# Two phase seams of a GLA and mLSTM block: a barrier left out, a clearing left out, three token tiles loaded earlier

**Profiler page.** How to read it: one execution, slowest core, us unless ns; L and a number is a source line. 1 busy time by engine, 2 the same in 40 slices (tenths; PEclk the granted TensorE clock), 3 DMA queues, 4 the chain that set the end, 5 groups by cost and what they waited for, 6 DMA issues and landing times. The chain is left out here.

```text
span 1904.8 us, 36507 instructions; the slowest of 8 cores (1864.3 to 1904.8 us)
## 1 busy us (share of the span) xinstructions
PE 1665.0 (87%) x12246; PEld 1048.0 (55%) x12246; DVE 947.6 (50%) x1787; ACT 718.9 (38%) x1573; POOL 554.7 (29%) x529
## 2 busy tenths in 40 slices
PE   8389889999478669889888858999999999999998
PEld 3156556777244446666555537878873444444443
DVE  1247776777355456666587841453553232322313
ACT  0145445675266534444366642233222121121211
POOL 4057864666377400121354520011011000000000
PEclk9769999999799889989899979999999999999999
DMA  9746885888789699997644339584479030300201
GB/s 251 143 141 193 227 194 134 206 230 183 173 190 213 123 107 155 160 178 144 150 97 117 114 78 241 111 209 121 106 210 316 3 111 1 89 22 12 78 1 67
DMA packets 260443, 266.49 MB, mean 140 GB/s; under 512 B 181041, under 2 KB 189233, under 8 KB 259524
## 3 DMA queue, kind: packets, MB, share of 16 engines
q1 hardware_dynamic: 242596, 215.16, 43.9%
q0 software_dynamic: 17664, 49.00, 16.7%
HBM read 198.42 MB, written 89.95 MB: 151 GB/s over the span
## 5 line engine op out<-in xcount | busy, mean ns | idle before, releaser
L1937 DVE TENSOR_TENSOR sb_ws<-sb_ws,ps 128x512 bf16<-128x512 f32 x88 | 60.3, 688 | 215.2 <-PE ps L1820 213.4
L1820 PE MATMUL ps<-sb_u2T,sb_big 128*128 128x512 bf16 x768 | 166.4, 379 | 0.0
L1865 ACT ACTIVATE sb_ws<-ps 128x512 f32<-128x512 f32 x88 | 52.1, 597 | 220.2 <-PE ps L1820 217.5
L1774 PE MATMUL ps<-sb_uT,sb_big 128*128 128x256 bf16 x1024 | 115.2, 275 | 20.7 <-PEq L78 17.3
L1178 PE MATMUL ps<-sb_big,sb_uc 128*128 128x512 bf16 x544 | 122.4, 379 | 4.9 <-DVE sb_macc L1432 4.3
L1820 PEld LDWEIGHTS ps<-sb_u2T,sb_big 128*128 128x128 bf16 x768 | 75.2, 98 | 90.6
L1963 POOL TENSOR_TENSOR sb_ws<-sb_ws 128x1024 bf16<-128x1024 f32 x16 | 37.6, 2350 | 292.7 <-DVE sb_ws L1901 292.7
L1774 PEld LDWEIGHTS ps<-sb_uT,sb_big 128*128 128x128 bf16 x1024 | 101.1, 99 | 35.0 <-issue 21.0
L1831 PE MATMUL ps<-sb_wb,sb_ws 128*128 128x512 bf16 x512 | 115.7, 379 | 4.6 <-DVE sb_ws L1937 4.6
L392 POOL TENSOR_TENSOR sb_u<-sb_xt,sb_big 128x1024 bf16<-128x1024 f32 x34 | 80.1, 2355 | 129.5 <-DVE sb_xt L727 129.5
L1820 PE MATMUL ps<-sb_u2T,sb_wfa 128*128 128x512 bf16 x448 | 100.6, 387 | 4.3 <-DVE sb_ws L1890 4.1
(11 more groups left out here) (256 smaller groups left out, 3706.9 us busy)
## 6 DMA issues: line engine op xcount, KB each, us to landing
sb_xs<-x SPq DMA_DIRECT2D x32, 512.0 KB, 5.4
wfi_bf<-w_ffn_in POOLq DMA_DIRECT2D x16, 704.0 KB, 15.5
sb_big<-w_in POOLq DMA_DIRECT2D x40, 256.0 KB, 10.8
u_scr<-sb_u SPq DMA_DIRECT2D x34, 256.0 KB, 3.3
sb_wa<-w_ada SPq DMA_DIRECT2D x16, 512.0 KB, 19.8
sb_uc<-w_ada SPq DMA_DIRECT2D x16, 512.0 KB, 4.5
sb_uTo<-w_ada POOLq DMA_DIRECT2D x16, 512.0 KB, 5.5
st_scr<-sb_stash SPq DMA_DIRECT2D x16, 512.0 KB, 4.2
```

The costliest lines, as they stand in the source:

```text
L1774: mm = pe.matmul(pb[:, cc * 256:(cc + 1) * 256], lhsT=w_[:, kc, c + cc * 128:c + cc * 128 + 128], rhs=rhs[:, kc, :], start=(kc == 0), stop ...
L1820: mm = pe.matmul(pb[:, :], lhsT=w_[:, kc, c:c + 128], rhs=u2T[q % 2][:, kc, :], start=(kc == 0), stop=(kc == 7))
L1865: act.activation(out=sa[n % 2], in_=ps[bk["fa"][n]][:, :], func=AF.Silu).then_inc(s["sa"], 1)
L1937: dve.tensor_tensor(out=hT[:, f, :], in0=sa[n % 2], in1=ps[bk["fb"][n]][:, :], op=ALU.mult).then_inc(s["hT"], 1)
```

**Starting point.**

- time, median of 3 runs: 1908.65 us (1899.31 to 2072.75)
- profiled execution: 1905.87 us, span of the slowest core (7) 1904.8 us
- spans of the eight cores: 1864.3 to 1904.8 us
- PE busy: 1665.0 us, 87% of the span
- DVE / ACT / POOL busy: 50% / 38% / 29%
- granted TensorE clock, core 7: 0.949

**Computes.**

```python
u   = modulate(rms_norm(x,   g1), sh1,  sc1)      # 4096 latent tokens, width 1024
u_c = modulate(rms_norm(ctx, g1), sh1c, sc1c)     # 256 context tokens; sh, sc = silu(c) @ w_ada + b_ada
p   = split(u @ w_in)
y_gla = head_rms_norm(bidirectional_gla(p, u_c)) * silu(p[3])       # row-major order
y_m   = head_rms_norm(bidirectional_mlstm(p, u_c)) * sigmoid(p[8])  # column-major order
gate_gla, gate_m = split(sigmoid(p[10]))
x = x + g1m * ((gate_gla * (y_gla @ w_br_gla) + gate_m * (y_m @ w_br_mlstm)) @ w_out)
x = x + g2m * swiglu(modulate(rms_norm(x, g2), sh2, sc2), w_ffn_in, w_ffn_out)
out = rms_norm(x, final_g)
```

**Modification.** The seam between adaLN and GLA keeps one barrier and loses the clearing and the second barrier. The buffers xs and their semaphores are allocated outside both phases, and SyncE requests GLA's first three token tiles at the end of its adaLN queue. The seam between mLSTM and the tail has no barrier: SyncE, TensorE and ScalarE wait on mLSTM's semaphores for what they reuse.

```diff
@@ ada_phase, on_sp
+                for i, src in enumerate((ctx_d[128:256, :], ctx_d[0:128, :], x_d[T - 128:T, :])):
+                    sp.dma_start(out=xs[i][:], in_=src).then_inc(s_x[i], 16)
@@ gla_phase, on_sp
                         if i >= 3:
                             sp.wait_ge(s["t"], i - 2)
-                        src = ctx_d[ti * 128:(ti + 1) * 128, :] if ti < 2 else x_d[(ti - 2) * 128:(ti - 1) * 128, :]
-                        sp.dma_start(out=xs[i % 3][:], in_=src).then_inc(s_x[i % 3], 16)
+                            sp.dma_start(out=xs[i % 3][:], in_=x_d[(ti - 2) * 128:(ti - 1) * 128, :]).then_inc(s_x[i % 3], 16)
@@ mlstm_phase
+            return s, s_wgt, s_wc
@@ tail, on_sp
+                sp.wait_ge(mls["y"], 16)
+                sp.wait_ge(s_wc, 16 * N_CAST)
                 loads(0)
@@ tail, on_pe
+                for n, cnt in (("hf", 16), ("hs", 16), ("r0", 16), ("G", 32)):
+                    pe.wait_ge(mls[n], cnt)
+                pe.wait_ge(s_wgt, 128)
                 for g in range(NA):
@@ tail, on_act
+                act.wait_ge(mls["y"], 16)
                 for g in range(NA):
@@ build
+                    xs = [alloc(stg, "xs%d" % i, [128, D], F32) for i in range(3)]
+                    s_x = [psem("g_x_in%d" % i) for i in range(3)]
                     with ExitStack() as st:
-                        ada_phase(st, SHSC, w, wg, wup, sccs, s_gw)
-                    phase_end()
+                        ada_phase(st, SHSC, w, wg, wup, sccs, s_gw, xs, s_x)
+                    nc.all_engine_barrier()
...
-                    mlstm_phase(st, wm, s_wkvq, wmo, s_u, s_gl, uT0, s_uT, sccs, uc, gl_m)
-                phase_end()
+                    last = mlstm_phase(st, wm, s_wkvq, wmo, s_u, s_gl, uT0, s_uT, sccs, uc, gl_m)
             with ExitStack() as st:
-                tail(st, wm, wmo, uT0, s_uT)
+                tail(st, wm, wmo, uT0, s_uT, *last)
```

More of the change, by code:

```diff
@@ L96, in build, with ada_phase @@
         flat = lambda t: t[:].rearrange("p a b -> p (a b)")
-        def ada_phase(st, SHSC, w, wg, wup, sccs, s_gw):
+        def ada_phase(st, SHSC, w, wg, wup, sccs, s_gw, xs, s_x):
             SHb, SCb = [SHSC[:, 0, :], SHSC[:, 1, :]], [SHSC[:, 2, :], SHSC[:, 3, :]]
@@ L175, in ada_phase, with gla_phase @@
             on_sp(); on_pool(); on_act(); on_pe(); on_dve()
-        def gla_phase(st, SHSC, w, wg, wup, s_gw, sccs, wG, uT0, wm, s_wkvq, uc, s_u, gl_m, s_gl):
-            xs = [alloc(st, "xs%d" % i, [128, D], F32) for i in range(3)]
+        def gla_phase(st, SHSC, w, wg, wup, s_gw, xs, s_x, sccs, wG, uT0, wm, s_wkvq, uc, s_u, gl_m, s_gl):
             xt = [alloc(st, "xt%d" % i, [128, D], F32) for i in range(2)]
@@ L232, in gla_phase @@
             s = {n: sem("g_" + n) for n in names}
-            s_x = [sem("g_x_in%d" % i) for i in range(3)]
             s_uT = [sem("g_uT_in%d" % i) for i in range(3)]
@@ L1589, in mlstm_phase, with tail @@
             on_sp(); on_pool(); on_pe(); on_act(); on_dve()
-        def tail(st, wm, wmo, uT0, s_uT):
+            return s, s_wgt, s_wc
+        def tail(st, wm, wmo, uT0, s_uT, mls, s_wgt, s_wc):
             wb2 = alloc(st, "wb2", [128, 8, 2048], BF16)
@@ L1645, in tail @@
             NA, NB_, NF = 8, 4, 22
+            N_CAST = 38
             def wfi_of(f):
@@ L1999, in build @@
                     wup = alloc(stg, "wup", [33, 2, 512], F32)
+                    xs = [alloc(stg, "xs%d" % i, [128, D], F32) for i in range(3)]
+                    s_x = [psem("g_x_in%d" % i) for i in range(3)]
                     with ExitStack() as st:
-                        ada_phase(st, SHSC, w, wg, wup, sccs, s_gw)
-                    phase_end()
+                        ada_phase(st, SHSC, w, wg, wup, sccs, s_gw, xs, s_x)
+                    nc.all_engine_barrier()
                     with ExitStack() as st:
-                        gla_phase(st, SHSC, w, wg, wup, s_gw, sccs, wG, uT0, wm, s_wkvq, uc, s_u, gl_m, s_gl)
+                        gla_phase(st, SHSC, w, wg, wup, s_gw, xs, s_x, sccs, wG, uT0, wm, s_wkvq, uc, s_u, gl_m, s_gl)
                     phase_end()
                 with ExitStack() as st:
-                    mlstm_phase(st, wm, s_wkvq, wmo, s_u, s_gl, uT0, s_uT, sccs, uc, gl_m)
-                phase_end()
+                    last = mlstm_phase(st, wm, s_wkvq, wmo, s_u, s_gl, uT0, s_uT, sccs, uc, gl_m)
             with ExitStack() as st:
-                tail(st, wm, wmo, uT0, s_uT)
+                tail(st, wm, wmo, uT0, s_uT, *last)
     return nc
```

**Forecast.** The prediction took both seams to be bounded by transfers rather than by TensorE. 12 us at the first plus 1 at the second made 13 off, against 1908.65 (other undisturbed run 1899.31): 1893 us likeliest, range 1882 to 1904.

**After the run.** The edit saved 1.3% of the run time.

| first timing | before | changed |
|---|---|---|
| runs, slowest core | 1899.31 to 1908.65 us, median 1903.58 (5) | 1875.07, 1878.32, 1878.73 us |
| ratio of the two | | 0.9868, 95% interval [0.9828, 0.9907] |
| profiled execution | 1905.87 us | 1878.73 us |
| spans of its eight cores | 1864.3 to 1904.8 us, mean 1884.2 | 1857.8 to 1877.4 us, mean 1868.0 |

Two things stand in the table: the mean core ended 16 us earlier, and the spread of the cores shrank from 40 to 20 us.

A forecast was written before the change was run, and what follows sets the result against it.

The forecast's parts named there:

- The wait for the first tile falls away: adaLN to GLA: with tiles already in SBUF, ScalarE starts as the barrier opens; 10.6 us fall away.
- The barrier either waits for GpSimd's w_in loads, leaving 8 us, or only the clearing did, leaving 17; 12 was taken: First seam: about 8 us gained if the single barrier waits for loads, 17 if only clearing waited; 12 taken.
- 3 had been estimated: First seam: three tiles added to the same engines delay GpSimd's loads, and so the single barrier, by 3 us.
- The term of 12: First seam's share of the forecast gain: 12 us, taken between about 8 and 17.
- The second seam gives 1 us and turns the early gates into a wait for weights: mLSTM to tail: gates start some 9 us earlier, but the queue moves about 1 us, so TensorE waits longer for weights.
- The sum, 13 us off: Whole kernel: 12 us from the first seam plus 1 from the second, 13 us off.
- Taking the 13 us off the slowest cores of two runs, 1908.65 and 1899.31 us: Whole kernel: 13 us off, against 1908.65 and another undisturbed run of 1899.31, gives 1893 us likeliest.
- a range of 22 us: Whole kernel: forecast time between 1882 and 1904 us, with 1893 likeliest.
- That the change might be slower, 1912 us, by w_in loads that the tiles delay by more than they save: First seam, strongest way to the other side: barrier waits for loads delayed beyond the 10.6 us saved; about 1912 us.

The follow-up runs named there:

- the second timing: The unaltered change timed again with more runs against the kernel before, on a second chip: 1889.3 us (7 runs), ratio 0.9956 [0.9914, 0.9998].

**Why the prediction was right about the change and wrong about the number.**

**The main cause.** The change makes the mean core about 12 us earlier, and most of that because GLA's first tiles lie ready behind adaLN: ScalarE squares the first one at 84.4 instead of 92.3 us (mean of eight cores). With all of the change the mean core ended at 1866.5 us against 1878.6 on the same chip, and with the seam behind adaLN alone at 1870.0 against 1881.1 on another. The rest of the 25 us first measured came from how far the slowest core stood above the mean: 9 us in the changed kernel's first three runs, but 20 when it was timed again, as in the kernel before (18 to 21), and the ratio was then 0.9956 instead of 0.9868. Those 9 us look like luck, and rare luck: of 14 later runs with the early tiles, seven of them with the tail's barriers back, three stood that low.

**The wait for the first tile falls away: right.** The prediction had 10.6 us from one core. ScalarE now starts at most 0.1 us after SyncE's first issue behind the barrier; before, it was 11.2 us later in the mean of eight cores, so 11.1 us went.

**The barrier either waits for GpSimd's w_in loads, leaving 8 us, or only the clearing did, leaving 17; 12 was taken: mis-sized.** The single barrier does wait. In all eight cores of both kernels GLA's first issue comes 1.9 to 2.6 us after the last w_in load landed, although that landing differs by up to 13 us between them. With the three tiles ahead of them those loads landed 3.9 us later in the mean, where 3 had been estimated; leaving out the clearing and the second barrier was worth 0.6. So the seam gave 11.1 - 3.9 + 0.6 = 7.8 us. The term of 12 was the middle of a fork, and one arm held: 8. The Trainium skill, in "DMA: Bandwidth & Descriptors", section "Issuing engines are not separate DMA queues", says that transfers issued by different engines run on the same 16 DMA engines and interleave; the later landing of GpSimd's loads behind SyncE's tiles agrees.

**The second seam gives 1 us and turns the early gates into a wait for weights: right in the traces, not shown in the times.** TensorE began its gates before the last mLSTM output and then waited 10.04 us for the branch weights on core 7, 3.05 before. From the last mLSTM output to the end of the kernel the four profiled executions without these barriers took 765.9 us in the mean (765.5 to 766.5), the two with them 767.0 and 767.6: 1.4 us. Yet with the barriers of this seam alone taken out the kernel was timed at 1.0117 and 1.0044 of the kernel before, both clear of 1 on the slow side, and why stays open.

**The sum, 13 us off: right for the mean core, but partly by luck.** The first seam gave 7.6 us over three traces with the early tiles against three without, not 12. Up to the last mLSTM output the gap was 9.8: GLA took 2.2 us longer and mLSTM 4.4 less. Traces of one kind differ among themselves by up to 5.4 us in mLSTM and 4.9 in GLA, so what makes the 2 us between 7.6 and 9.8 stays open; the prediction had no term for them, and they make up for part of the term that was too large.

**Taking the 13 us off the slowest cores of two runs, 1908.65 and 1899.31 us: the step that failed.** It treats the slowest core as a core like the others, only late. It isn't: on core 7 of the profiled execution the third chunk of mLSTM's first pass took 32.0 us, against 17 to 19 on five other cores, because token transposes landed after up to 30.3 us. Such a third chunk, of 24 us or more, fell on three cores of that execution, on two with the tail's barriers alone taken out, on none when that was profiled again, on one with the seam behind adaLN alone changed, and on one each in two profiled executions of the changed kernel. In each of the five executions that had one, the slowest core was one of them. With GpSimd's conversion loads of the FFN weights started three chunks later, the third chunk took 14.5 us on every core. The change left this stall about as it was: the third chunk takes 20.1 us in the mean of all cores, both over the three traces with the early tiles and over the three without. So the slowest core is a draw from a spread of some 20 us, 1908.65 was the highest of five draws with a median of 1903.58, and a range of 22 us around such a draw, for another draw, was too narrow: 1878.32 us lay 3.7 below it, while the second timing's 1889.3 lay inside.

**That the change might be slower, 1912 us, by w_in loads that the tiles delay by more than they save: refuted.** The loads landed 3.9 us later in the mean and 11.1 us of waiting went. Three cores did gain nothing at the first seam (core 7: first tile at 87.31 and 87.67 us) because their loads landed 11 to 12 us later, while three others gained 15 to 17; but these had changed places as the earlier and the later core of a pair. The two cores that kept their places had their loads 4.2 and 4.0 us later and their first tile 7.4 and 8.9 us sooner.

**What to carry to other kernels.**

A barrier can cost what the loads still open on GpSimd's queue cost: compare, core by core, the last landing with the first issue behind it before pricing the barrier itself, and expect little from thinning it out while the loads stay (0.6 us here). When the metric is the slowest of several cores, forecast the mean core and the spread apart: look for the one stage in which the slowest core differs from the others, and if that is a stall that falls on another core in each execution, time enough runs that a lucky draw isn't read as a gain. And where the cores of a pair take turns in being served first, a single core before and after compares the turns and not the change.

**What the runs showed of the hardware.**

The barrier behind adaLN opened 1.9 to 2.6 us after the last of GpSimd's w_in loads had landed (last issue plus longest landing) on all 64 cores of the eight profiled executions: 2.5 to 2.6 with the clearing and the second barrier, 1.9 to 2.0 without.

In five of the six profiled executions with the conversion loads in their usual place a third chunk of 24 us or more occurred in mLSTM's first pass (one such core also had a fourth of 24.1), and in seven of the eight cases on the core that entered mLSTM later of a neighbouring pair (0 and 1, 2 and 3, and so on), in pairs whose cores entered within 6.1 us of each other. Eight pairs further apart had none, and nine of the 16 closer ones had none either. With the limit a little lower the pattern is weaker: in the second profiled execution of the changed kernel a third chunk of 23.4 us fell on core 0, the earlier of its pair. The Trainium skill's "HBM Reference", introduction and section "Specifications (TRN2)", says that two cores of a pair share their memory's bandwidth; the runs fit that, but none forced a distance between the cores, so it isn't shown to be the cause.

At the second seam TensorE ran at half its clock behind its ten idle microseconds. The windows of core 7 of the changed kernel (stretch, us, busy time of each engine, granted clock, DMA share, GB/s):

```profile
1117.30:1127.30 10.00, 0.00 (x0) 0.02 (x1) 0.00 (x0) 0.60 (x1) 0.00 (x0) 0.75 1.06 283
1127.30:1130.00 2.70, 2.69 (x13) 1.94 (x14) 0.00 (x0) 0.00 (x0) 0.00 (x0) 0.50 1.02 346
```

The granted clock was 0.50, the level of 1.2 GHz, until about 1132 us (0.85 from 1132 to 1134), and the 64 products took 9.71 us; before, behind a wait of 3.05 us at full clock, 7.15. It cost little here, since the next group's tokens came at 1145.33 and TensorE waited 1.31 us for them.
